# Two-layer streaming encoder on eight cores: unchunked state passes, pool weights folded on chip, scans behind masks, matrices spread

## What was changed

Four edits in one diff.

**State passes.** The recurrence's state is carried over a whole pass at once: the scan runs over all n columns, ACT forms exp(b_last - b) straight from the scan with its last column as bias, `mids`, `tail` and the subtraction are gone, PE sums the chunks' products in one PSUM bank, and DVE updates the state with 2 instructions for each k (8 or 6 before). DVE, no longer ACT, copies `kTt` out of PSUM. The list of `states()` is written anew.

**Pool weights.** In pass 0 ACT scales the lower half of `w_out` (`wcs`), PE multiplies it by `pool_w` transposed (`wc`, 8 matmuls of 512 columns), ACT copies the product to SBUF and SP stores it in DRAM. `pm` and ACT's scaling are gone; `pool_diff` writes straight into `cat`. Each of layer 0's output weight tiles is loaded by two DMAs of half the size.

**Order in layer 0.** The second stream's convolutions stand right behind the first stream's statistics, each followed by an `lna` of stream 0; tiles 10 and 11 of stream 1 and its statistics come after them, ahead of `out`. The 16 matrices of pass 0 are spread over tiles 1 to 11.

**Scans.** DVE's part of `ln` becomes a step `sc` of its own, which in a full pass stands behind the masks of `ra`.

```diff
@@ steps()
-                        if m == 0 and i >= 4:
-                            yield "mat", m, i - 4
+                        if m == 0:
+                            if 0 < i:
+                                yield "mat", m, i - 1 + max(0, min(i - 5, 5))
+                            if i == 4:
+                                yield "wcs", m
+                            if 5 <= i < 9:
+                                yield "wc", m, i - 5
                         if i >= 4:
                             yield "in", m, 1, i - 4
-                        if m == 0 and i >= 4:
-                            yield "mat", m, i + 4
+                            if m == 0 and 5 <= i < 10:
+                                yield "mat", m, 2 * i - 5
...
                     yield "stat", m, 0
+                    for jb in range(4):
+                        yield "conv", m, 1, jb
+                        yield "lna", m, 0, jb
                     yield "in", m, 1, 10
...
                     yield "in", m, 1, 11
...
+                    yield "stat", m, 1
                     yield from rest(m, 0)
@@ recurrence()
                     if k:
                         yield "ra", m, k - 1
+                    yield "sc", m, k
@@ states()
                 for p in range(1, 4):
-                    x, last = 2 * p, p == 3
+                    x, y = 2 * p, 2 * p + 1
                     yield "hp", m, x, 0
                     yield "hp", m, x, 1
+                    if p == 3:
+                        yield "hp", m, x, 2
+                        yield "hp", m, x, 3
+                    yield "hp", m, y, 0
+                    yield "hp", m, y, 1
                     yield "ra", m, x - 2
...
                     yield "ra", m, x - 1
...
                     yield "ln", m, x
+                    yield "ln", m, y
+                    if p == 3:
                         yield "nrm", m + 1, "mix", 0, 0
                         yield "nrm", m + 1, "mix", 0, 1
+                        yield "rb", m, x - 2
+                    else:
+                        yield "hp", m, x, 2
+                        yield "rb", m, x - 2
+                        yield "hp", m, x, 3
+                    yield "sc", m, x
+                    yield "sc", m, y
                     yield "ex", m, x
+                    yield "rb", m, x - 1
+                    if p == 3:
                         yield "hn", m + 1, "mix", 0, 0
+                    yield "hp", m, y, 2
+                    yield "ex", m, y
+                    yield "hp", m, y, 3
@@ pe_program, "rb"
+                        if not full:
+                            w.wait_ge(r_kTs, m, k)
+                            b = bank("ds", m, k, among=range(6))
+                            for hh in range(2):
+                                w.wait_ge(h_it, m, k, hh)
+                                for c in range(ch):
+                                    cs = slice(c * 128, (c + 1) * 128)
+                                    ins = pe.matmul(ps[:, b, hh * 128:hh * 128 + 128], kTt[:, r3, hh, cs], itok[:, r3, hh, cs], start=c == 0, stop=c == ch - 1)
@@ act_program, "ex"
+                        if not full:
+                            for hh in range(2):
+                                w.wait_ge(h_sc, m, k, hh)
+                                act.activation(Lb[:, k % 2, hh, 0:n], Eb[:, k % 2, hh, 0:n], AF.Exp, scale=-1.0, bias=Eb[:, k % 2, hh, n - 1:n]).then_inc(h_ex.h, h_ex.mark(m, k, "n" if hh else "n0"))
...
+                            act.activation(xr[:, k % 4, :, 0:1], Eb[:, k % 2, :, n - 1:n], AF.Exp).then_inc(h_ex.h, h_ex.mark(m, k, "x"))
@@ dve_program, "ra" and "rb"
+                        if not full:
+                            w.wait_ge(r_tr, m, k)
...
+                            dve.tensor_copy(kTt[:, k % 3, :, 0:n], ptb[:, 0:2 * n].rearrange("p (a b) -> p a b", a=2)).then_inc(r_kTs.h, r_kTs.mark(m, k))
...
+                            for hh in range(2):
+                                dve.scalar_tensor_tensor(S2[:, hh, :], S2[:, hh, :], xr[:, k % 4, hh, 0:1], ps[:, banks.of["ds", m, k], hh * 128:hh * 128 + 128],
+                                                         ALU.mult, ALU.add).then_inc(r_U.h, r_U.mark(m, k, hh, ch - 1))
@@ pool_program, w_out, layer 0
+                    pool.dma_start(out=w8[:, i, 0:4].rearrange("p k c -> p (k c)"), in_=wout_d[mo]).then_inc(w8_in[i].h, by // 2)
+                    pool.dma_start(out=w8[:, i, 4:8].rearrange("p k c -> p (k c)"), in_=wc_d[mo]).then_inc(w8_in[i].h, by // 2)
@@ sp_program
+                sp.dma_start(out=wpo.rearrange("p g c -> p (g c)"), in_=wpo_d).then_inc(wpo_in.h, wpo_in.mark("pool", by=16))
```

More of the change, by code:

```diff
@@ L393, in states @@
-                yield "ex", m, 1
+                for k in range(2):
+                    for t in range(4):
+                        yield "hp", m, k, t
+                        if (k, t) == (0, 0):
+                            yield "nrm", m, "mix", 1, 1
+                            yield "hn", m, "mix", 1, 1
+                        if t == 1:
+                            yield "ln", m, k
+                            yield "sc", m, k
+                    yield "ex", m, k
                 for p in range(1, 4):
-                    x, last = 2 * p, p == 3
+                    x, y = 2 * p, 2 * p + 1
@@ L599, in pe_program @@
                         else:
-                            b, rows = bank("o", m, "mix", l, s, mo), range(8) if l else (4, 5, 6, 7, 0, 1, 2, 3)
+                            b, rows = bank("o", m, "mix", l, s, mo), range(8) if l else (4, 5, 0, 1, 2, 3, 6, 7) if s else (4, 5, 6, 7, 0, 1, 2, 3)
                         for k in rows:
@@ L647, in pe_program @@
                         ins.then_inc(r_tr.h, r_tr.mark(m, k))
-                        banks.free_at(b, r_kT, m, k)
+                        banks.free_at(b, r_kT if full else r_kTs, m, k)
                         if full:
@@ L773, in act_program @@
                         ins.then_inc(ca_s.h, ca_s.mark(m, s, jb))
-                    elif kind == "pm":
-                        s, g = step
-                        w.wait_ge(po_mm, m, s, g)
-                        if m and is_full(m - 1):
-                            w.wait_ge(y_out[0], m - 1)
-                            w.wait_ge(y_out[1], m - 1)
-                        act.activation(cat[:, s, 4 + g, 0:n], ps[:, banks.of["pm", m, s, g], 0:n], AF.Identity, scale=PSC[:, g:g + 1]).then_inc(ca_p.h, ca_p.mark(m, s, g))
+                    elif kind == "wcs":
+                        w.wait_ge(wpo_in, "pool")
+                        for g in range(4):
+                            act.activation(wpob[:, g, :], wpo[:, g, :], AF.Identity, scale=PSC[:, g:g + 1]).then_inc(wc_s.h, wc_s.mark(g))
+                    elif kind == "wc":
+                        g, = step
+                        for h in range(2):
+                            w.wait_ge(wc_mm, g, h)
+                            act.copy(wc[h][:, :, g, :], ps[:, banks.of["wc", g, h], :].rearrange("p (a b) -> p a b", a=4)).then_inc(wc_ev.h, wc_ev.mark(g, h))
                     elif kind == "out":
@@ L988, in dve_program @@
                             pool_diff(m, 0, 3)
-                        if s and jb:
-                            pool_diff(m, 1, jb - 1)
+                        if s and jb % 2:
+                            pool_diff(m, 1, jb // 2)
                     elif kind == "stat":
```

151 lines of the change are left out of this document (80 added, 71 removed).

## The program it belongs to

```python
d = (pooled - ug)                                   # means minus the frame, 4 groups of 128
p = einsum('btgc,gcd->btgd', d, pool_w).reshape(B, T, D_POOL) * pool_scale
h = h + concatenate([a, p], axis=-1) @ w_out        # layer 0

f = lb + (1 - lb) * sigmoid(f_raw);  k = 1 - f      # layer 1, b = running sum of log f
S = exp(b_last)[..., None] * S + einsum('bhsk,bhsv->bhkv', k * exp(b_last - b), v)
o = scores(q, k, b) @ v + (q * exp(b)) @ S
o = rmsnorm(o) * gn_g * silu(g) @ w_out
```

## The kernel as it stood

| | |
|---|---|
| runs of the kernel before | 2489.32, 2441.2, 2623.63 us (median 2489.32) |
| profiled execution | 2445.11 us; span of its slowest core (core 3) 2443.7 us |
| even cores 0, 2, 4, 6 | 2289.3 to 2299.8 us, mean granted TensorE clock 0.960 to 0.961 |
| odd cores 1, 3, 5, 7 | 2428.1 to 2443.7 us, clock 0.938 to 0.944 |
| busy on core 3 | PE 2136.2 us (87%), DVE 986.8 (40%), ACT 851.1 (35%), POOL 525.3 (21%) |
| chain that ended last | PE 63%, DVE 12%, issue 8%, DMA 6%, ACT 5% |

### One profiled run, no edit

One profiled execution on the slowest core, in us unless ns is written; L12 is line 12 of the kernel. 1 busy time (PEld: TensorE's weight loads), 2 busy tenths in 40 slices (PEclk: granted clock), 3 DMA queues, 4 the chain that ended last, 5 costly groups with the idle time before them and its releaser, 6 DMA issues.

```text
span 2443.7 us, 43493 instructions; the slowest of 8 cores (2289.3 to 2443.7 us)
## 1 busy us (share of the span) xinstructions
PE 2136.2 (87%) x15336; PEld 1332.6 (55%) x15336; DVE 986.8 (40%) x1892; ACT 851.1 (35%) x1600; POOL 525.3 (21%) x932
## 2 busy tenths in 40 slices
PE   4789999798999978799958799988899958977896
PEld 1544444554444455456535456555556646866685
DVE  3752115665321276432276432166522323236522
ACT  3341113636211264521144521166512224136421
POOL 1521101433110031321121421112121132212220
PEclk8989999898999989899989899998999979998999
DMA  5535625424553553367454367433566766955594
GB/s 127 134 57 83 100 52 153 101 44 66 82 78 73 94 154 55 55 108 124 85 164 64 56 104 125 87 45 61 100 104 104 159 152 105 146 92 87 92 168 97
DMA packets 152153, 240.43 MB, mean 98 GB/s; under 512 B 56960, under 2 KB 69376, under 8 KB 149376
## 3 DMA queue, kind: packets, MB, share of 16 engines
q0 software_dynamic: 85392, 181.05, 45.6%
q1 hardware_dynamic: 65856, 55.40, 7.3%
q10 hardware_dynamic: 688, 1.11, 0.2%
HBM read 400.16 MB, written 9.96 MB: 168 GB/s over the span
## 4 chain that ended last, share of the span: by engine, by line
PE 63%; DVE 12%; issue 8%; DMA 6%; ACT 5%; SPq 5%; POOL 2%; DVEq 0%; ACTq 0%; POOLq 0%
PE ps L510 54%; PE ps L603 4%; DVE hn L947 4%; DMA w<-ffn_w 3%; SPq L1286 3%; DVE Eb L1041 3%; PE ps L538 2%; DMA cat<-cvb 1%; DMA hT<-xt 1%; ACT Lb L833 1%; SPq L1256 1%; PE ps L646 1%; ACT cvb L772 1%; DVE Lb L1055 0%; ACT L833 0%
## 5 line engine op out<-in xcount | busy, mean ns | idle before, releaser
L510 PE MATMUL ps<-hn,w 128*128 128x384 bf16 (+2 forms) x7040 | 1227.4, 335 | 60.3 <-DVE hn L947 37.0
L510 PEld LDWEIGHTS ps<-hn,w 128*128 128x128 bf16 x7040 | 700.8, 100 | 561.8 <-issue 124.8
L1126 POOL DMA_DIRECT2D w<-ffn_w x364 | 192.3, 530 | 1108.5 <-PE ps L510 910.7
L510 PE MATMUL ps<-h,w 128*128 128x384 bf16 (+2 forms) x2464 | 406.7, 327 | 19.1 <-DMA w<-ffn_w 19.1
L1024 DVE TENSOR_TENSOR h<-ps,tmp 128x384 bf16<-128x384 f32 (+2 forms) x308 | 171.2, 558 | 619.1 <-PE ps L510 578.9
L793 ACT ACTIVATE tmp<-ps 128x384 f32<-128x384 f32 (+2 forms) x308 | 150.2, 491 | 623.4 <-PE ps L510 622.0
L510 PEld LDWEIGHTS ps<-h,w 128*128 128x128 bf16 x2464 | 240.6, 98 | 182.4 <-issue 24.2
L712 ACT ACTIVATE sq<-hT 128x384 bf16<-128x384 f32 (+2 forms) x240 | 122.5, 529 | 512.6 <-DVE hT L1016 502.4
L1016 DVE TENSOR_TENSOR hT<-hT,ps 128x384 f32<-128x384 f32 (+2 forms) x224 | 120.1, 552 | 397.4 <-PE ps L510 310.8
L947 DVE SCALAR_TENSOR_TENSOR hn<-hT,par_sb,rstd 128x384 bf16<-128x384 f32 (+2 forms) x256 | 174.7, 789 | 76.9 <-ACT rstd L707 76.9
L603 PE MATMUL ps<-cat,w 128*128 128x512 bf16 (+2 forms) x640 | 141.4, 368 | 69.6 <-DMA cat<-cvb 36.5
(11 more groups left out here) (129 smaller groups left out, 1578.9 us busy)
## 6 DMA issues: line engine op xcount, KB each, us to landing
w<-ffn_w POOLq DMA_DIRECT2D x308, 256.0 KB, 4.8
w<-ffn_w POOLq DMA_DIRECT2D x56, 704.0 KB, 8.4
w<-hg_in POOLq DMA_DIRECT2D x112, 256.0 KB, 7.3
cmat<-conv_matrices SPq DMA_DIRECT2D x16, 1152.0 KB, 16.4
w<-w_in POOLq DMA_DIRECT2D x60, 256.0 KB, 4.9
w<-w_out POOLq DMA_DIRECT2D x40, 256.0 KB, 4.9
hT<-xt SPq DMA_DIRECT2D x14, 512.0 KB, 7.4
hT<-xt SPq DMA_DIRECT2D x16, 384.0 KB, 5.8
```

The source lines that it names most:

```text
L510: ins = pe.matmul(out, lhs(k), rhs(k), start=k == 0, stop=k == nk - 1)
L1126: pool.dma_start(out=arr[:, i].rearrange("p k c -> p (k c)"), in_=src).then_inc(landed[i].h, landed[i].mark(*key, by=16))
```

## Measured

Run time went down by 3.5%.

The changed kernel takes 2362.6 us (median of 4 runs, 2358.2 to 2373.1). Against the kernel before the ratio is 0.965, with a 95% interval of 0.961 to 0.969: faster by 3.5%. The forecast was 2366 us, within 2326 to 2405. Some executions of either kernel run at a lower clock on one die or both; the ratios leave them out, so a kernel's median and its ratio do not always say the same, and where they differ the ratio counts.

What follows compares the result with a forecast made beforehand. It took PE on the odd cores (sums for core 3) as the bound, losing time to waits and lower clock in the state passes. State passes -48, mixer -14, pass 0 -5, recurrence -12: -79 from 2445 gives 2366 us, range 2326 to 2405.

Steps and rivals of the forecast that it cites:

- State passes, -48: Three state passes: waits -54, clock -15, new kTt wait +11, less 10 for hidden waits; ends -69 and -20.
- in the new order PE does ...: State passes: a pair's transposes come up at 22.3 us, the chain to them ends at 20.6, so 54 us of waits go.
- The slack of 4 us: State passes: assumed margin between the end of the chain to kt and the moment PE reaches the pair's transposes.
- The neighbour: State passes: POOL squaring the next pass's input delays DVE's chain once a pass by about the slack, costing 0 to 1 us.
- the rival for it: State passes: POOL's burst holds one DVE instruction of the chain, 8.8 us a pass, 2392 us; chance 0.15.
- New wait for `kTt`: Start of the next pass: DVE copies kTt after hn of stream 1; PE waits 2.9 us, with clock +11 in three passes.
- Mixer, -14: End of layer 0's mixer: stream 1's statistics ahead of out bring SP's copies forward, 2 to 3 us in each of five passes.
- pass 0, -5: Start of pass 0: spreading the matrices gives back about half of a 5.58 us wait and some 4 of lower clock.
- The pool chain: Rival at the mixer's end: pool blocks, needing POOL's sums and DVE's difference, end after SP's copies; 2390 us, chance 0.1.
- `w_out`, 0: Layer 0's output weights: 80 half-size issues in place of 40 on POOL's queue land ahead of the copies, cost 0.
- Recurrence, -12: Two full passes: masks ahead of scans free 17.5 us of waits; bank limits it to 1.4, taken 1.0, times 12; ends 0, -17.
- The clock rival: Dense stretches, all cores: with idle time gone the granted clock falls below 0.94; 2527 us at 0.93, chance 0.07.

Runs made afterwards that it cites:

- the later burst: Changed kernel, but POOL's 16 squares of a state pass start only when DVE has finished the keys kt of k = 3; two counting runs, 2338.1 and 2346.8 us.
- the old order: Changed kernel with the old list of steps in the state passes (each scan right behind its log), arithmetic without chunks kept; 2364.7 us, ratio 0.966.

## Afterwards

### Why the prediction came out

The total was 3 us off, but that is partly luck: several of its steps were wrong and made up for each other. Its sum of -79 was worked out for core 3, and core 3 lost 94 us. The kernel's time, that of the slowest core, fell by 84.5 (2445.1 to 2360.6 us), since the slowest is now core 5, which lost 77.

- **State passes, -48 forecast, -51 measured.** The step "in the new order PE does ..." gave the order as what removes the waits. The runs show the arithmetic (52 us of it, with DVE's copies), and 9.5 for the order; the burst, which costs the new kernel 14 us and the old one 4, takes 10 off again. The slack of 4 us was a choice (the sum itself gives 22.3 - 20.6 = 1.7), and it was there: the held `kt` was 16.0 us late and PE waited 11.0 for it, which leaves 5, and without the burst the transposes wait for no `kt` in any of the three passes of core 3. The clock, -15, was sized about right: busy time fell by 11.6. For the 10 us that I took off for hidden waits no run shows a cause of that kind; the burst took about as much.
- **The neighbour.** "0 to 1 us" was wrong for the sum, and the rival for it half right: on core 3 not 8.8 us in each pass but 15 in one (137.0 against 122 without it) and none in the others; on core 1 some 5 more in the third pass. I weighed how often such an instruction had got through, where one row had shown that one needn't.
- **New wait for `kTt`**: forecast 2.9 us in three passes, measured 2.7, 1.7 and 1.4. (With 1 us of clock each the forecast adds up to 11.6, which I put at 11.)
- **Mixer, -14 and pass 0, -5**: measured -12 in four passes and -6 in pass 0. The steps were mis-assigned: folding, priced at 0, gave about half of it, the order the rest, and spreading the matrices, priced at -5, nothing that the runs can tell. "PE still waiting there for SP's copies" was right. The pool chain didn't come: none of PE's waits is for the pool's blocks any more.
- **`w_out`, 0**: wrong by a little; PE waited 7.3 us, in four waits, for the new halves. Behind the longest of these waits, in pass 1, PE waited again for SP's copies soon after, so not all of it is a loss.
- **Recurrence, -12, at most -17: measured -20.5.** The failed step is "17.5 us of waiting can go". On core 3 none went: the wait for the state update is 22.4 us, for 17.5 before (and 3.9 more for the masks at the tiles), and idle time was 52.8 us before and 52.6 after. That the bank would bind was right: PE waited for it 14 times, 7 in each recurrence. But I left the clock out of this part: two waits of like length may or may not cost it, and here that was 20 us. My end of -17 went with it, since 1.4 us a time assumed that the matmuls ahead of the tile keep their speed.
- **The clock rival** didn't come: the feed-forward shows 1.00 still.

### What to carry to other kernels

When PE's busy time falls for the same matmuls, look at the clock before crediting a saved wait: compare idle and busy separately in each stretch. A row where one instruction lasts as long as another engine's whole burst is a hazard that any shift of the schedule can put on the path or take off; give such a burst gaps, and compare variants only after. Check a gain on the other cores and sizes before giving it one cause. An edit that works for a reason other than the one you gave leaves the next gain in place: here, one swapped pair of steps on DVE gave 15 us more.

### What the runs showed of the hardware

- A DVE instruction with two inputs in SBUF that began 0.13 us ahead of POOL's 16 queued squares lasted 17.21 us; with each square waiting for the one before, 2.28 us. In the second state pass a scan that began inside a burst lasted 5.17 us, to 1.1 us behind the burst's end; in the third pass three scans lasted 1.51 us each, half a microsecond more than the one ahead of them (0.97). Some sit out the rest of the burst, some a part of one square. The burst's own length tells which: the 16 squares of 512 columns took 15.99 us where they held DVE, and 21.63 and 22.99 us where DVE came in between (the later burst, the old order). What decides it stayed open. The Trainium skill ("SBUF — State Buffer", "Who interferes with whom") has the two engines exclude each other for one instruction at a time; the spaced squares agree with that (2.28 us), and so do the queued ones of the old order (at most 2.10), but not those of the changed kernel (17.21), and there the measurement decides.
- Two waits of PE of 0.88 and 1.59 us, half a microsecond of work apart, were followed by two matmuls that took 0.94 us for 0.49 and by 48 at a mean granted clock of 0.84; around waits of 0.88 and 1.95 us with 3.4 us of work between them it was 1.00.
